# The norms' reciprocal roots: a square root and a reciprocal replaced by a logarithm and an exponential on ScalarE

### What does this kernel compute?

```python
def rms_norm(x, gain):
    xf = x.astype(jnp.float32)
    y = xf * lax.rsqrt(jnp.mean(xf * xf, axis=-1, keepdims=True) + RMS_EPS)
    return (y * gain.astype(jnp.float32)).astype(x.dtype)

def first_block(x, ...):
    h = rms_norm(x, mix_norm_pre)                       # "mix"
    ...                                                 # RG-LRU branch and forgetting attention, merged
    x = x + rms_norm(mix_out, mix_norm_post)            # "post"
    h = rms_norm(x, ffn_norm_pre)                       # "ffn"
    ...                                                 # up, conv, gelu * value, down
    x = x + rms_norm(ffn_out, ffn_norm_post)            # "post2"

def second_block(x, ...):
    for layer in range(2):
        y = rms_norm_2(h, norm_mix[layer])              # "n0", "n1"
        y = mixer(y)            # layer 0: HGRN2, with its own output norm "o"; layer 1: MoBA attention
        h = h + y
        h = h + swiglu(rms_norm_2(h, norm_ffn[layer]))  # "f0", "f1"
    return rms_norm_2(h, final_norm)                    # "final"
```

### Which lines change?

The square root on ScalarE and the reciprocal on VectorE go. ScalarE takes the natural logarithm of the mean square plus epsilon and then the exponential of minus one half of it, both for the 256 columns of RSTD and, at "n1", for the two columns of RCOL. The one-element square roots and exponential that stood ahead of the norms, to have a table loaded early, become loads of one table set that holds both functions. A new one stands ahead of "n1".

```diff
             def rms(norm, columns=False):
                 act.wait_ge(stat_done, NORMS[norm] + 1)
-                A(RSTD, bank[4][:, 0:S], ACT.Sqrt, scale=1.0 / D, bias=der[:, D_EPS:D_EPS + 1]).then_inc(rms_ready, 1)
+                eps = der[:, D_EPS:D_EPS + 1]
+                A(RSTD, bank[4][:, 0:S], ACT.Ln, scale=1.0 / D, bias=eps).then_inc(ms_log, 1)
+                act.wait_ge(ms_log, NORMS[norm] + 1)
+                A(RSTD, RSTD, ACT.Exp, scale=-0.5).then_inc(rstd_ready, 1)
                 if columns:
-                    A(RCOL, bank[4][:, S:S + 2], ACT.Sqrt, scale=1.0 / D,
-                      bias=der[:, D_EPS:D_EPS + 1]).then_inc(col_rms, 1)
+                    A(RCOL, bank[4][:, S:S + 2], ACT.Ln, scale=1.0 / D, bias=eps).then_inc(col_log, 1)
+                    act.wait_ge(col_log, 1)
+                    A(RCOL, RCOL, ACT.Exp, scale=-0.5).then_inc(col_ready, 1)
+
+            def norm_tables():
+                act.preload_act_table_set("natural_log_exp_and_others")
...
-            A(touch, touch, ACT.Sqrt)
+            norm_tables()
...
             for t in range(C):
                 multiplied(PART["wo"] + t)
                 if t == 0:
-                    A(touch, touch, ACT.Sqrt)
+                    norm_tables()
...
-            A(touch, touch, ACT.Exp)
+            norm_tables()
...
                     if j % per == per - 1:
                         split(norm, j // per)
+                    if norm == "n1" and j == per * C - 5:
+                        norm_tables()
...
-            def rstd(norm, with_columns=False):
-                dve.wait_ge(rms_ready, NORMS[norm] + 1)
-                v.reciprocal(RSTD, RSTD).then_inc(rstd_ready, 1)
-                if with_columns:
-                    dve.wait_ge(col_rms, 1)
-                    v.reciprocal(RCOL, RCOL).then_inc(col_ready, 1)
+            def rstd(norm):
                 dve.wait_ge(rstd_ready, NORMS[norm] + 1)
```

More of the change, by code:

```diff
@@ L165, in build @@
         ones_ready = sem("ones_ready")
-        sq_ready, stat_done, rms_ready, rstd_ready = (
-            sem(n) for n in ("square_ready", "stat_done", "rms_ready", "rstd_ready"))
+        sq_ready, stat_done, ms_log, rstd_ready = (
+            sem(n) for n in ("square_ready", "stat_done", "mean_square_log", "rstd_ready"))
         ht_ready, hh_ready, hl_ready, x_ready = sem("h_ready"), sem("h_hi_ready"), sem("h_lo_ready"), sem("x_ready")
@@ L193, in build @@
         bias_masked = sem("bias_masked")
-        acc_ready, col_rms, col_ready = sem("squares_summed"), sem("column_rms"), sem("column_rstd")
+        acc_ready, col_log, col_ready = sem("squares_summed"), sem("column_log"), sem("column_rstd")
         u_conv, f_raw, q_ready, og_ready = sem("conv_tap_ready"), sem("forget_sigmoid"), sem("q_ready"), sem("og_ready")
@@ L1172, in _ @@
             step("mv", 0)
-            rstd("n1", with_columns=True)
+            rstd("n1")
             dve.wait_ge(bias_in, 32)
```

### Where does the old version spend its time?

One profiled execution on the slowest core, in us unless ns is written; L12 is line 12 of the kernel. 1 busy time (PEld: TensorE's weight loads), 2 busy tenths in 40 slices (PEclk: granted clock), 3 DMA queues, 4 the chain that ended last, 5 costly groups with the idle time before them and its releaser, 6 DMA issues.

```text
span 1194.5 us, 23920 instructions
## 1 busy us (share of the span) xinstructions
PE 1170.8 (98%) x8502; PEld 1099.6 (92%) x8502; DVE 910.9 (76%) x1346; ACT 710.5 (59%) x1129; POOL 379.3 (32%) x397
## 2 busy tenths in 40 slices
PE   8999999999999999998999999999999999999996
PEld 8999989999899999888999988888899999888886
DVE  7866897867699998548898698777666768877754
ACT  6598655554467777445754566666555556666552
POOL 3444000700445555222000135545320006555431
PEclk9999999999999999999999999999999999999999
DMA  6556433376546555562534256556765435655661
GB/s 214 180 191 215 139 124 108 125 269 188 193 119 184 188 178 184 205 193 85 182 107 138 72 161 209 186 184 200 257 196 191 142 111 181 203 179 189 207 201 69
DMA packets 56627, 204.47 MB, mean 171 GB/s; under 512 B 6688, under 2 KB 6840, under 8 KB 56432
## 3 DMA queue, kind: packets, MB, share of 16 engines
q1 hardware_dynamic: 54288, 197.35, 51.1%
q0 software_dynamic: 1696, 5.13, 1.2%
q10 hardware_dynamic: 576, 1.05, 0.2%
HBM read 202.43 MB, written 2.63 MB: 172 GB/s over the span
## 4 chain that ended last, share of the span: by engine, by line
PE 90%; DVE 7%; ACT 1%; DMA 1%; issue 0%; POOL 0%; DVEq 0%; SPq 0%; POOLq 0%; ACTq 0%
PE bank L1382 20%; PE bank L1388 15%; PE bank L1389 14%; PE bank L1390 14%; PE bank L1383 11%; PE bank L1652 2%; PE bank L1385 2%; PE bank L1489 2%; PE bank L1490 2%; PE bank L1491 2%; DVE w_lo L679 2%; DVE h_two L709 1%; PE bank L1576 1%; DVE work L834 1%; DVE work L733 1%; PE bank L1566 1%
## 5 line engine op out<-in xcount | busy, mean ns | idle before, releaser
L679 DVE TENSOR_TENSOR w_lo<-raw,w_hi 128x1024 fp32r<-128x1024 f32 x374 | 477.7, 1284 | 130.2 <-ACT w_hi L276 125.2
L276 ACT ACTIVATE w_hi<-raw 128x1024 fp32r<-128x1024 f32 x374 | 392.0, 1052 | 136.4 <-PE bank L1390 66.0
L1388 PE MATMUL bank<-h_two,w_hi 128*128 128x256 f32 x1184 | 342.4, 289 | 11.4 <-DVE h_two L709 7.5
L1389 PE MATMUL bank<-h_two,w_hi 128*128 128x256 f32 x1184 | 335.6, 283 | 0.0
L1390 PE MATMUL bank<-h_two,w_lo 128*128 128x256 f32 x1184 | 335.5, 283 | 0.0
L1388 PEld LDWEIGHTS bank<-h_two,w_hi 128*128 128x128 f32 x1184 | 227.5, 192 | 17.9 <-issue 9.0
L1389 PEld LDWEIGHTS bank<-h_two,w_hi 128*128 128x128 f32 x1184 | 227.8, 192 | 0.3
L1390 PEld LDWEIGHTS bank<-h_two,w_lo 128*128 128x128 f32 x1184 | 227.6, 192 | 0.0
L1382 PE MATMUL bank<-h_two,w_hi 128*128 128x512 f32 x616 | 221.5, 398 | 1.0 <-DVE h_two L709 1.0
L1383 PE MATMUL bank<-h_two,w_lo 128*128 128x256 f32 x704 | 183.6, 281 | 0.0
L1382 PE MATMUL bank<-u_two,w_hi 128*128 128x512 f32 x455 | 161.0, 397 | 0.0
(11 more groups left out here) (244 smaller groups left out, 1851.8 us busy)
## 6 DMA issues: line engine op xcount, KB each, us to landing
raw<-in_stream SPq DMA_DIRECT2D x374, 512.0 KB, 3.6
bias_rows<-bias_row POOLq DMA_DIRECT2D x1, 1536.0 KB, 15.2
work<-in_x_t SPq DMA_DIRECT2D x2, 512.0 KB, 6.2
work<-in_x_t POOLq DMA_DIRECT2D x1, 1024.0 KB, 5.7
work<-bias_rows POOLq DMA_DIRECT2D x1, 1024.0 KB, 11.1
out<-work ACTq DMA_DIRECT2D x4, 256.0 KB, 2.4
work<-in_lmask POOLq DMA_DIRECT2D x1, 512.0 KB, 7.3
work<-bias_rows POOLq DMA_DIRECT2D x1, 512.0 KB, 6.5
```

The lines of the kernel that those rows point to most:

```text
L276: A(w_hi[:, slot, :], raw[:, slot, :], ACT.Copy).then_inc(hi_ready, 1)
L679: v.tensor_tensor(w_lo[:, slot, :], raw[:, slot, :], w_hi[:, slot, :].bitcast(F32), ALU.subtract).then_inc(lo_ready, 1)
L1388: mm(out, w_hi[:, slot, s], r_two[:, 0, :], start=start, stop=False)
L1389: mm(out, w_hi[:, slot, s], r_two[:, 1, :], start=False, stop=False)
```

### How long did it take before?

| what | before |
|---|---|
| median of 3 runs | 1196.15 us (1195.58 to 1196.34) |
| profiled execution, its own time | 1196.31 us |
| profiled execution, span | 1194.5 us |
| TensorE busy | 1170.8 us, 98% |
| VectorE busy | 910.9 us, 76% |
| ScalarE busy | 710.5 us, 59% |
| GpSimd busy | 379.3 us, 32% |
| mean granted TensorE clock | 0.996 |
| one table load on ScalarE | 1.283 us |

### What did the forecast say?

TensorE, busy for 98% of the span, was taken to bound the kernel. Savings at "post", "post2" and "final", 1.39 + 1.39 + 1.35 = 4.1 us, led from 1196.15 to 1192.0 us, range 1190.6 to 1193.6.

### Did it help?

Change in run time: -0.21%.

| | before | after |
|---|---|---|
| median of 17 runs each | 1196.12 us (1195.37 to 1197.01) | 1193.60 us (1192.64 to 1194.01) |
| ratio, 95% interval | | 0.9979, 0.9972 to 0.9987 |
| profiled execution, its own time | 1196.31 us | 1193.68 us |
| span | 1194.5 us | 1191.8 us |

The change makes the kernel 2.5 us faster (by the interval, 1.6 to 3.3 us). 4.1 us were forecast; the measured median stands at the upper end of the stated range, 1193.6.

What follows compares the result with a forecast made beforehand.

Steps and rivals of the forecast that it cites:

- the exposed norms: "post", "post2" and "final": the norms where TensorE has nothing to do until the root is ready; only they cost time.
- The root gets 1.39 us shorter: At "post" and "post2", root to first scaling: 2.36 us become 0.97; at "final" about 1.35 of 2.29 us go.
- the saving passes on whole: At "post": TensorE's idle time before the next matmul, 1.98 us, exceeds the 1.39 us saved, so all of it counts.
- The exchange on ScalarE of the one-column warm-ups for bare table loads: Ahead of the norms on ScalarE: the loads of tables that go were claimed to bring nothing.
- The other seven norms: Norms hidden behind matmuls: no TensorE wait listed for an evacuation by the root; what VectorE gains there brings nothing.
- Sum: Whole kernel: 1.39 + 1.39 + 1.35 = 4.1 us less, from 1196.15 to 1192.0 us.
- The strongest way to a slower time: Both functions reload tables (1.283 us each) at each norm: 3.5 us more, 1199.7 us; slower by over 0.2%: chance 0.03.

### Why was the prediction wrong?

What the change does is what was predicted; where its gain ends up is not. The lead below is how much earlier TensorE starts the same matmul, counted in program order from 0, than in the kernel before.

- **Only the exposed norms matter: "post", "post2", "final".** Mostly right. With "final" alone changed the kernel took 1194.78 us against 1196.44, and the root there went from 2.29 to 0.95 us; with "post" and "ffn" alone it took 1195.30 against 1196.37. "post2" was not run alone; in the trace of the kernel after, TensorE gains 1.3 us there (lead -0.16 ahead, +1.15 behind).
- **The root gets 1.39 us shorter at "post" and "post2" and 1.35 us at "final".** Right within 0.05 us where it was measured: 2.36 became 1.01 us at "post" and 2.29 became 0.95 us at "final". The logarithm took 0.47 us and the exponential 0.42, with 0.03 us between the two.
- **At "post" the saving passes on whole.** This is the step that failed. TensorE did come out of "post" ahead (by 1.19 us at its first matmul), but at the beginning of the first block's down product, 477.38 us, the lead was 0.00, after a wait of 1.19 us for GpSimd where it had waited 0.13. The prediction followed the saving to the next matmul and not to the next place where TensorE meets another engine's work.
- **The exchange on ScalarE of the one-column warm-ups for bare table loads brings nothing.** It was put at nothing together with the loads that go, and it is the cause of the step above. At down one table load stands in both kernels; what went is the one-column square root behind it, and that cost about 1 us. VectorE and GpSimd both read two SBUF tensors there and were 0.09 us apart; 0.11 us less on ScalarE turned their order round, and GpSimd's subtraction went from 0.74 to 1.79 us with TensorE waiting behind it. With one one-column exponential put back into the changed kernel it took 1192.19 us instead of 1193.60, with GpSimd back at 0.74 us. With the warm-up taken out of the kernel before and nothing else changed it took 1197.37 us instead of 1196.44, with 1.79 us on GpSimd and the same wait of 1.19 us.
- **The other seven norms hide behind matmuls and bring nothing.** Missed by a little. The list of waits showed none for an evacuation, but VectorE's reciprocal of 1.75 us at "o" also stood in front of its low halves of the weights, which came just in time (ready at 690.29 us, used at 690.34). The trace after gains 0.4 us between "o" and "f0", and so does the trace with these two norms alone changed (1195.70 us against 1196.37, an interval that holds no change, so this rests on the traces).
- **Sum.** Forecast were 4.1 us; as made, the change brings 2.5 us (1193.60 against 1196.12). With the one-column pass kept it brings 4.25 us (1192.19 against 1196.44), and that this is so close to the forecast is luck: in its trace the three exposed norms bring 1.19, 1.29 and 1.35 us of lead, 3.8 in all, and of the rest 0.44 us stand at matmul 100 already, where the kernel as made, with the same code up to down, stands at -0.13. The main cause of the measured speed-up is the shorter root at the exposed norms, 1.25 to 1.34 us each; the main cause of what is missing is the reversed order of VectorE and GpSimd at the beginning of down: TensorE lost 1.28 us of lead there, 1.05 of them at one matmul, against 0.19 us with the one-column pass put back. In the trace the whole account is: "post" +1.25, beginning of down -1.28, "post2" +1.31, "o" and "f0" +0.43, "final" +1.34, and -0.28 us in all at the start and in the other stretches, together 2.77 us.
- **The strongest way to a slower time, tables loaded anew at each norm, did not occur.** No load stands between the logarithm and the exponential in the rows of the kernel after. The Trainium skill, "ScalarE: Activation LUTs", section "Table sets: the hidden batching unit", says that one set holds both functions; the trace agrees, with 0.51 us from the start of the logarithm to the start of the exponential, less than the 1.28 us of one load.

Why GpSimd took 1.79 us: whichever of the two engines starts second waits for the other. VectorE's first subtraction there, timeline of VectorE from 475.5 us in the kernel before (GpSimd first) and from 475.2 us in the kernel after (VectorE first):

```profile
476.67 1.74 DVE L679 TENSOR_TENSOR w_lo<-raw,w_hi 128x1024 fp32r<-128x1024 f32 x1 [1.42 <-ACT w_hi L276]
```

```profile
475.52 1.23 DVE L689 TENSOR_TENSOR w_lo<-raw,w_hi 128x1024 fp32r<-128x1024 f32 x1 [1.33 <-ACT w_hi L276]
```

With GpSimd first, GpSimd takes 0.74 us and VectorE's first subtraction 1.74, its second 1.21. With VectorE first, VectorE's first takes 1.23 us and is through at 476.74, GpSimd's ends 0.58 us later, and VectorE's second takes 1.74. So VectorE loses 0.5 us in either order (its pair takes 2.87 and 2.89 us), while GpSimd loses 1.05 us in one order alone, and TensorE is waiting for GpSimd. By the Trainium skill, "SBUF — State Buffer", section "Who interferes with whom", a VectorE instruction with two SBUF inputs contends with a GpSimd instruction that reads SBUF, and "Issue order, not op shape, decides who blocks." The traces agree: with VectorE first by 0.01 us GpSimd's took 1.79 us in both kernels without the one-column pass, with GpSimd first by 0.08 to 0.09 us it took 0.74 in all five kernels with it.

The start of an execution differs as well, by up to 0.7 us of lead at matmul 100, and it goes with TensorE's granted clock. From 11 to 14.5 us the clock is at half (1.2 GHz) in the kernel before, in the changed kernel (lead -0.13) and in the kernel before without the warm-up (-0.12). It is at full speed (2.4 GHz) there in the changed kernel with the pass put back (+0.44), and in those with "post" and "ffn" alone (+0.47) and with "o" and "f0" alone (+0.56); with "final" alone it falls later and the lead is +0.19. Ahead of the half clock in the kernel before, TensorE was busy for 0.95 of 3.70 us; with full clock in the changed kernel with the pass put back, for 2.08. The changed kernel with and without the pass has the same code there, so the start is no effect of an edit, and differences of some tenths between two medians are read from the leads alone.

Open: how often the executions without a trace began at half clock; and why the changed kernel loses 0.2 us again behind "f0" (0.26 us of lead go at one matmul, 7484, at 1008.77 us of the kernel before, and as much with the one-column pass put back).

### What carries over to other kernels?

Follow a saving past the next matmul to every later place where the busiest engine meets another engine's result, and note by how much that result was early; a lead is kept only if what feeds that place moves too. Where two engines that contend start within 0.1 us of each other, a pass of one column can be worth 1 us; keep such passes when a change is made elsewhere, or look at the order again afterwards. Before two traces are compared, look at the granted clock at their start: here 0.6 us of lead went with it. A chain of ScalarE root and VectorE reciprocal (2.3 us for 256 columns here) is cheaper as logarithm and exponential on ScalarE (1.0 us) when one table set with both is loaded ahead, and the place to look for its worth is where TensorE waits for the norm, and where VectorE has other work in line behind the reciprocal.

### What did the runs show of the hardware that was not expected?

- VectorE's reciprocal of 128x256 float32 took 1.75 us, four times the 0.42 us of a product of the same size.
- The order in which two contending instructions of VectorE and GpSimd start, 0.01 to 0.09 us apart, decided over 1.05 us on GpSimd (0.74 or 1.79 us) and over as much of TensorE's time (a wait of 0.13 or 1.19 us), while VectorE lost 0.5 us in either order.
- Between executions of the same code up to there the granted clock from 11 to 14.5 us was at either level, 1.2 or 2.4 GHz, and with it TensorE's lead at matmul 100 differed by 0.57 us.
- A change of table set cost 1.28 us and no more: the ScalarE pass ahead of the load ended at 473.11 us, the load ran from 473.13, and the next pass started at 474.42. The Trainium skill, "ScalarE: Activation LUTs", section "What ACT_TABLE_LOAD costs", gives 1283 ns for the load, as here, and about 1380 ns of drain on top for each switch, which these rows do not show; here the measurement decides.
